# Compression of keys and values on TensorE: sixteen products in one row group of the output, or in four 32-column groups

## What was changed

The 30 columns of an offset become 32: each head has 16 columns, the last of which VectorE clears (two memsets). The 16 products of `hidden` go in turn to four groups of 32 rows of `ps_a`, so that each group adds up four offsets. ScalarE copies all 128 rows of each result to `hid_parts` without gelu. The four transposes become four products with `hid_parts` as the stationary operand and a constant of four stacked 32 x 32 identities (`sum_parts`, 32 more columns of constants) as the moving one, which turns the rows and adds the four groups in one. Then ScalarE reads the sums from `ps_a`, applies gelu and writes `hid`, in place of VectorE's copy; TensorE waits for that (`gelu_done`) before it multiplies with `w2`. The new gelu stands on ScalarE's queue behind the second half of the split of unit k+5.

```diff
+NCP = 16
...
-K_END = K_CNT + len(POOLS) * PAD
+K_SUM = K_CNT + len(POOLS) * PAD
+K_END = K_SUM + 32
...
-        hid = sb("hid", [P, 2, 2, G2 * NC])
+        hid = sb("hid", [P, 2, 2, G2 * NCP])
...
-        cmp_k = scr[:, 7 * NB:7 * NB + CS * G2 * NC].rearrange("p (l g c) -> p l g c", l=CS, g=G2)
-        cmp_v = s1[:, 0, 0:CS * G2 * NC].rearrange("p (l g c) -> p l g c", l=CS, g=G2)
+        cmp_k = scr[:, 7 * NB:8 * NB].rearrange("p (l g c) -> p l g c", l=CS, g=G2)
+        cmp_v = s1[:, 0, :].rearrange("p (l g c) -> p l g c", l=CS, g=G2)
...
-        hid_rows = q_cur[0:G2 * NC, :, :]
+        hid_parts = q_cur
+        sum_parts = cst[:, K_SUM:K_SUM + G2 * NCP]
...
-            def gelu(i):
+            def hidden_parts(i):
                 act.wait_ge(hid_done, i + 1)
-                act.activation(hid_rows[:, i, :], ps_a[0:G2 * NC, 0, i * CH:(i + 1) * CH], ACT.Gelu_apprx_tanh).then_inc(gelu_done, 1)
+                act.activation(hid_parts[:, i, :], ps_a[:, 0, i * CH:(i + 1) * CH], ACT.Copy).then_inc(parts_copied, 1)
+
+            def gelu():
+                act.wait_ge(hid_turned, 1)
+                act.activation(hid[:], ps_a[:, 0, 0:4 * G2 * NCP].rearrange("p (i h c) -> p i h c", i=2, h=2), ACT.Gelu_apprx_tanh)\
+                   .then_inc(gelu_done, 1)
...
-            gelu(0)
+            hidden_parts(0)
             splits(0, k + 4)
-            gelu(1)
+            hidden_parts(1)
             for g in range(G2):
                 split(0, k + 5 + g, 0)
                 queries(g)
                 split(0, k + 5 + g, 1)
+                if g == 0:
+                    gelu()
...
             for t in range(2):
+                dve.memset(cmp_in[t][:, :, :, NC:NCP], 0.0)
                 for g in range(G2):
...
-                        ins = dve.tensor_tensor(cmp_in[t][rows, :, g, :], src.rearrange("p (c l) -> p l c", l=CS),
+                        ins = dve.tensor_tensor(cmp_in[t][rows, :, g, 0:NC], src.rearrange("p (c l) -> p l c", l=CS),
...
-            dve.wait_ge(hid_turned, 1)
-            dve.tensor_copy(hid[:], ps_a[:, 0, 0:4 * G2 * NC].rearrange("p (i h c) -> p i h c", i=2, h=2)).then_inc(hid_copied, 1)
             queries(1)
...
-                    pe.wait_ge(gelu_done, 1)
+                    pe.wait_ge(parts_copied, 1)
                 for l in range(CS):
-                    ins = pe.matmul(ps_a[0:G2 * NC, 0, i * CH:(i + 1) * CH], cmp_in[i][:, l, :, :].rearrange("p g c -> p (g c)"),
-                                    cmp_w[i][:, l // 8, (l % 8) * CH:(l % 8 + 1) * CH], start=(l == 0), stop=(l == CS - 1))
+                    part = slice(l % 4 * G2 * NCP, (l % 4 + 1) * G2 * NCP)
+                    ins = pe.matmul(ps_a[part, 0, i * CH:(i + 1) * CH], cmp_in[i][:, l, :, :].rearrange("p g c -> p (g c)"),
+                                    cmp_w[i][:, l // 8, (l % 8) * CH:(l % 8 + 1) * CH], start=(l < 4), stop=(l >= CS - 4))
...
-            pe.wait_ge(gelu_done, 2)
+            pe.wait_ge(parts_copied, 2)
             for i in range(2):
                 for half in range(2):
-                    c = (2 * i + half) * G2 * NC
-                    ins = turn(ps_a[:, 0, c:c + G2 * NC], hid_rows[:, i, half * P:(half + 1) * P], G2 * NC)
+                    c = (2 * i + half) * G2 * NCP
+                    ins = pe.matmul(ps_a[:, 0, c:c + G2 * NCP], hid_parts[:, i, half * P:(half + 1) * P], sum_parts, start=True, stop=True)
...
-            pe.wait_ge(hid_copied, 1)
+            pe.wait_ge(gelu_done, 1)
...
+    t[:, K_SUM:K_SUM + G2 * NCP] = np.tile(np.eye(G2 * NCP, dtype=f), (P // (G2 * NCP), 1))
```

More of the change, by code:

```diff
@@ L299, in program @@
         hid_turned = sem("cmp_hidden_turned")
-        hid_copied = sem("cmp_hidden_copied")
+        gelu_done = sem("cmp_gelu_done")
         cmp_ready = sem("cmp_in_ready")
         hid_done = sem("cmp_hidden_done")
-        gelu_done = sem("cmp_gelu_done")
+        parts_copied = sem("cmp_parts_copied")
         cmp_done = sem("cmp_out_done")
@@ L1754, in _ @@
                     ins = pe.matmul(ps_a[g * DH:(g + 1) * DH, 0, 128:128 + NC], w2c[:, 0, half, :],
-                                    hid[:, 0, half, g * NC:(g + 1) * NC], start=(half == 0), stop=(half == 1))
+                                    hid[:, 0, half, g * NCP:g * NCP + NC], start=(half == 0), stop=(half == 1))
             ins.then_inc(cmp_done, 1)
@@ L1758, in _ @@
                 for half in range(2):
-                    ins = pe.matmul(ps_a[0:NC, 0, 256 + g * DH:256 + (g + 1) * DH], hid[:, 1, half, g * NC:(g + 1) * NC],
+                    ins = pe.matmul(ps_a[0:NC, 0, 256 + g * DH:256 + (g + 1) * DH], hid[:, 1, half, g * NCP:g * NCP + NC],
                                     w2c[:, 1, half, :], start=(half == 0), stop=(half == 1))
```

## What the kernel has to compute

```python
def compress_blocks(k, pe, w1, w2):
    B, G, S, dh = k.shape
    ...
    n_cmp = S // CMP_STRIDE - ratio + 1
    blocks = jnp.concatenate([chunks[:, :, j:j + n_cmp] for j in range(ratio)], axis=3)
    flat = (blocks + pe).reshape(B, G, n_cmp, CMP_BLOCK * dh)
    return jax.nn.gelu(flat @ w1) @ w2
...
    k_cmp = rope(compress_blocks(kc, pe_k, ck_w1, ck_w2), pos_c)
    v_cmp = compress_blocks(vc, pe_v, cv_w1, cv_w2)
```

## The kernel as it stood

| | us |
|---|---|
| median of 3 runs | 1323.15 (1322.78 to 1323.89) |
| the profiled execution, its own time | 1324.6 |
| its span in the trace | 1322.8 |
| TensorE busy | 1273.7, 96% |
| VectorE busy | 813.5, 61% |
| ScalarE busy | 588.4, 44% |
| bytes moved | 214.14 MB, 162 GB/s on average |

### Its profile

The page is one execution under the profiler, slowest core; times in us unless marked ns, Lnnn a source line. Parts: engine busy times, 40 slices in busy tenths (PEclk is TensorE's granted clock), DMA queues, the critical chain, the costliest instruction groups (busy, mean ns, idle before and its releaser), DMA issues.

```text
span 1322.8 us, 22749 instructions
## 1 busy us (share of the span) xinstructions
PE 1273.7 (96%) x8688; PEld 1143.5 (86%) x8688; DVE 813.5 (61%) x1293; ACT 588.4 (44%) x884; POOL 62.6 (5%) x72
## 2 busy tenths in 40 slices
PE   5899999999999999999998999997999999999997
PEld 3688888888886899889998999997798889999997
DVE  2677777753345655876665465555567767665664
ACT  2443234322243346554444556445335565544542
POOL 1000000000001000000000000002013102000001
PEclk9899999999999999999998999997999999999998
DMA  9554444453224334333453554543533224455542
GB/s 390 227 191 191 191 191 185 181 199 131 85 80 160 127 132 166 125 119 120 167 191 145 193 199 162 190 166 120 191 111 113 96 96 163 160 193 190 186 177 77
DMA packets 30957, 214.14 MB, mean 162 GB/s; under 512 B 3376, under 2 KB 4656, under 8 KB 5936
## 3 DMA queue, kind: packets, MB, share of 16 engines
q1 hardware_dynamic: 30032, 209.73, 43.2%
q10 hardware_dynamic: 864, 3.56, 0.7%
HBM read 212.23 MB, written 1.05 MB: 161 GB/s over the span
## 4 chain that ended last, share of the span: by engine, by line
PE 88%; DVE 5%; ACT 3%; DMA 2%; issue 1%; DVEq 0%; SPq 0%; ACTq 0%
PE ps_u L1501 26%; PE ps_u L1502 26%; PE ps_u L1503 26%; PE ps_a L1448 1%; PE ps_a L1437 1%; DMA scr<-in_mods 1%; PE ps_a L1717 1%; DMA raw<-in_stream 1%; DVE w_lo L838 1%; PE ps_a L1465 1%; ACT w_hi L483 1%; DVE sq L915 1%; PE ps_a L1654 1%; PE ps_a L1639 1%; PE ps_a L1813 1%
## 5 line engine op out<-in xcount | busy, mean ns | idle before, releaser
L1501 PE MATMUL ps_u<-x_hi,w_hi 128*128 128x256 f32 (+1 forms) x1744 | 544.2, 312 | 15.0 <-DVE x_lo L926 10.4
L1502 PE MATMUL ps_u<-x_lo,w_hi 128*128 128x256 f32 (+1 forms) x1744 | 537.9, 308 | 0.0
L1503 PE MATMUL ps_u<-x_hi,w_lo 128*128 128x256 f32 (+1 forms) x1744 | 537.4, 308 | 0.0
L838 DVE TENSOR_TENSOR w_lo<-raw,w_hi 128x1024 fp32r<-128x1024 f32 x322 | 393.8, 1227 | 220.1 <-ACT w_hi L483 218.4
L483 ACT ACTIVATE w_hi<-raw 128x1024 fp32r<-128x1024 f32 x322 | 337.6, 1054 | 286.1 <-PE ps_u L1503 245.4
L1501 PEld LDWEIGHTS ps_u<-x_hi,w_hi 128*128 128x128 f32 x1744 | 336.2, 193 | 39.7 <-issue 20.8
L1502 PEld LDWEIGHTS ps_u<-x_lo,w_hi 128*128 128x128 f32 x1744 | 336.3, 193 | 15.4 <-issue 0.5
L1503 PEld LDWEIGHTS ps_u<-x_hi,w_lo 128*128 128x128 f32 x1744 | 336.3, 193 | 15.4
L1501 PE MATMUL ps_u<-h_hi,w_hi 128*128 128x256 f32 (+1 forms) x800 | 246.0, 308 | 0.7 <-DVE h_lo L1417 0.7
L1502 PE MATMUL ps_u<-h_lo,w_hi 128*128 128x256 f32 (+1 forms) x800 | 245.1, 306 | 0.0
L1503 PE MATMUL ps_u<-h_hi,w_lo 128*128 128x256 f32 (+1 forms) x800 | 245.1, 306 | 0.0
(11 more groups left out here) (235 smaller groups left out, 837.7 us busy)
## 6 DMA issues: line engine op xcount, KB each, us to landing
raw<-in_stream SPq DMA_DIRECT2D x153, 1024.0 KB, 4.8
wide_scr<-in_mods SPq DMA_DIRECT2D x18, 1024.0 KB, 6.9
scr<-in_mods SPq DMA_DIRECT2D x18, 1024.0 KB, 7.1
raw<-in_stream SPq DMA_DIRECT2D x8, 768.0 KB, 4.1
x<-in_tokens ACTq DMA_DIRECT2D x2, 1024.0 KB, 14.2
wide_scr<-in_cmp_w SPq DMA_DIRECT2D x2, 1024.0 KB, 9.2
sq<-in_cmp_w SPq DMA_DIRECT2D x2, 1024.0 KB, 7.8
out<-x SPq DMA_DIRECT2D x4, 256.0 KB, 2.2
```

Of the source, the lines that this page charges most:

```text
L838: dve.tensor_tensor(w_lo[:, k % 2, cols], raw[:, k % 2, cols], w_hi[:, k % 2, cols].bitcast(F32), ALU.subtract).then_inc(l_ready, 1)
L1501: pe.matmul(dst, wh, xh, start=(kc == 0), stop=False)
L1502: pe.matmul(dst, wh, xl, start=False, stop=False)
L1503: ins = pe.matmul(dst, wl, xh, start=False, stop=(kc == span - 1))
```

## Expected

TensorE, 88% of the chain, was taken to bound the kernel. Two bursts at -10.20 us and the sums at +0.57 made -9.6 us, so 1313.5 us from a median of 1323.15, range 1312.2 to 1317.0.

## Measured

Run time went down by 0.77%.

The changed kernel takes **1313.66 us** (median of 4 runs, 1311.73 to 1314.92), the kernel before beside it 1322.97 us (4 runs). The ratio is 0.9923 with a 95% interval of 0.9902 to 0.9945, so it is faster: the medians lie 9.3 us apart, and the ratio makes 10.2. The forecast was 1313.5 us, in a range from 1312.2 to 1317.0. The profiled execution took 1314.33 us with a span of 1312.3; before it was 1324.6 with 1322.8. Lines of the changed kernel are shifted: L1727 is `hidden`, L1757 the four sums, L1510 to L1512 the units, L486 ScalarE's split, L700 the copy of the parts, L704 gelu, L848 VectorE's split, L1764 the first product with `hid`.

A forecast was written before the change was run, and what follows sets the result against it.

The forecast's parts named there:

- The bound: TensorE is 88% of the chain, so time taken off its queue reaches the end in full unless something else becomes late.
- The two bursts: TensorE's `hidden` products, units k+1 to k+5: each burst goes from 7.02 to 1.92 us, two save 10.20 us.
- The price taken from the modulation's products: 32 grouped instructions of the same shape elsewhere in this kernel take 1.84 us, 0.058 each.
- the 0.08 us for the edges: Added to each burst's 1.84 us, from 16 grouped instructions between two units taking 1.00 us instead of 0.92.
- The figure of 3.07 times: The Trainium skill's speedup for four row groups; with it a burst takes 2.29 us and the kernel 1314.3 us.
- The four sums: On TensorE, eight instructions at L1448's 0.115 us, 0.92 us, replace transposes of 0.35 us: 0.57 us more.
- What was costed at nothing: Memsets, 128-row copies, gelu behind the sums, VectorE's dropped copy and loads: all beside other work, adding or saving nothing.
- The weight loads set the pace: Rival: 110 ns loads cannot run beside other groups' products, so a burst takes 3.60 us; 1316.9 us, 5%.
- the rule on the row group: The Trainium skill's rule: a load overlaps products in flight only where the row group differs; here all use 128 rows.
- The clock falls for a moment, or stays low: Two rivals: clock falls briefly behind each burst, 1316.4 us, 7%; or stays low until the stage ends, 1328.7 us, 4%.
- The groups don't overlap: Rival: bursts stay at 7.02 us and only the sums are added, +0.6 us; 1323.7 us, 4%.

The follow-up runs named there:

- one group: Against the changed kernel, all 16 products of a burst go to rows 0 to 31: 1324.18 us, ratio 1.0006.
- group after group: Against the changed kernel, four offsets in a row go to the same group, 1111 2222 3333 4444: 1320.38 us, ratio 0.9975.
- threes: Against the changed kernel, products go to the groups in the order 111 222 333 444 1 2 3 4: 1317.96 us, ratio 0.9945.
- pairs: Against the changed kernel, products go to the groups in the order 11 22 33 44 11 22 33 44: 1314.82 us, ratio 0.9929.

## Review

### Why the prediction was right

**The bound.** It held: the gain of the stage, 9.97 us, went through the chain, and the spans differ by 10.5. The 0.35 us between (10.5 - 10.15) arises behind unit k+5. It is within what executions differ by: from the first burst to the end of the span it is 383.5 us before, and 373.2, 373.9 and 373.8 us in the three traces of the changed kernel.

**The two bursts.** Forecast 1.92 us each, measured 1.86; two of them give 2 x (7.02 - 1.86) = 10.32 us instead of 10.20. The price taken from the modulation's products was the right one, but the 0.08 us for the edges were mostly counted twice. Bursts of 128 and of 32 instructions, 7.05 and 1.86 us, make (7.05 - 1.86)/96 = 0.054 us an instruction and 0.13 us for the edges, and the 1.84 us of the earlier trace rows held most of those already. The figure of 3.07 times, from another shape, would have been too low: 7.02/1.86 is 3.77.

**The four sums.** This is the term that was mis-sized: 0.81 us for eight instructions, where L1448 gave 0.92. That makes +0.46 against the transposes' 0.35, not +0.57. The price of one was right: by the starts in the traces, seven of the eight take 0.11 us each, as L1448's do, and only the first is shorter, 0.03 us. Besides, the four 128-column transposes ahead of them take 955.53 to 955.96, 0.43 us, where they took 0.54; with these, the stretch went from 0.89 to 1.24 us, **+0.35**. I had no step for that. By the starts it is the fourth of them alone, which has 0.20 us to the next instruction before and 0.11 now. With one group the transposes take 0.44 us too, so it has nothing to do with the groups; what about the instruction behind them makes the difference is open. The stage's sum is then -10.32 + 0.35 = -9.97 us, where -9.6 was forecast. Both errors go the same way, 0.4 us together; that the median lies within 0.2 us of the forecast is luck, since the four runs alone scatter over 3.2 us.

**What was costed at nothing.** Each cover held. The memsets took 0.18 us with 3.12 us of idle time left ahead of the split that follows (3.2 forecast). The copy of 128 rows took 0.39. Gelu ended 3.7 us before it was wanted (3.9 forecast), and ScalarE's next split had 1.03 us to spare (1.2). Unit k+4's weights had landed when ScalarE came for them.

**The rivals.**
- *The weight loads set the pace:* fallen. The loads of L1727 in the changed kernel (duration min/median/max, first and last start):

```profile
L1727 PEld LDWEIGHTS ps_a<-wide_scr,scr x32: 106/110/110, 939.1 to 940.5; 128*32 128x32 f32 x32
```

  32 loads of 110 ns are 3.5 us and lie within a burst of 1.86, so they run beside products and beside each other. All groups use all 128 rows; the rule on the row group, which the prediction weighed, does not hold for column groups here.
- *The clock falls for a moment, or stays low:* fallen. It is 1.00 in every window above, and with bursts four times as long too. What made it fall in the earlier trace rows behind 415 us was not tried.
- *The groups don't overlap:* fallen; one group alone takes 7.03 us.

### What to carry to other kernels

Products with few stationary columns that are added up anyway can be spread over four 32-column groups and added by one constant product: here the bursts became 3.77 times shorter, and the sums added 0.35 us net, because transposes that were there before fell away. Without transposes to replace, my estimate from these figures is that it pays where the products take over 0.81/(1 - 1/3.77) = 1.1 us on an engine that is the bound; no run here tried that. Write the groups in turn, since the order alone moved a burst from 1.86 to 4.52 us; and price the new form from a row of the same shape in the same kernel.

### What the hardware showed that was not expected

That the order of the products among the groups matters, and how: group after group 4.52 us, threes 3.23, pairs 1.90, in turn 1.86. The Trainium skill ("TensorE: Matmul & The Clock Gate", Part 3, "What overlaps and what doesn't") says that products start and end strictly in the order of the program. If every start waited for the one ahead of it, the fours would have come out near the 6.4 us that I expected by that; 4.52 and the two lanes in the windows speak against it, and so do the counts in the threes, where products of later groups start ahead of earlier ones. The theory of two products held by each group was fitted to the fours and the pairs, and gave the threes beforehand to within 0.13 us; measured bursts lie 0.01 to 0.16 us above its places. The counts by stretch in the threes and the fours fit it too. It is a model that fits six orders on one shape; that the chip has a queue of that depth for each group, and not something else with the same effect, was not shown.
